# Scatter products of the expert stage in pieces of four output tiles in place of two

### Which function is being tuned?

```python
combine = jnp.sum(jax.nn.one_hot(expert_id, N_EXPERTS, dtype=jnp.float32)
                  * weight[..., None], axis=1)          # two of 32 experts for each token
def expert_block(args):
    tk, c = args
    hid = jax.nn.silu(jnp.einsum('td,edf->tef', tk, w1)) * jnp.einsum('td,edf->tef', tk, w3)
    hid = hid * c[:, :, None].astype(hid.dtype)
    return jnp.einsum('tef,efd->td', hid, w2)
...
x = x + hierarchical_moe(h2, ...)                       # D = 1024, D_EXPERT = 256
```

### What does the change do?

The scatter tiles of the second half group go to the places 2 and 4 of the next group, four at each, in place of two at each of 0, 1, 2 and 3. Those of the first half group go to 13 and 15, four at each, in place of two at each of 12 to 15. VectorE's order has its adds, `weighed`, `hidden`, `turned` and `low` moved to suit. The number of products, adds and bytes is as before, and the last half group's scatter is not touched.

```diff
@@ PE: unit(g, n)
-                    elif n < 4:
+                    elif n < 8:
                         if more and n == 0:
                             tables(g + 1)
                         elif more and n == 2:
                             turn_tables(g + 1)
-                        if g:
-                            scatter(g - 1, 1, 2 * n)
-                            scatter(g - 1, 1, 2 * n + 1)
-                    elif n < 8:
-                        pass
+                        if g and n in (2, 4):
+                            for m in range(2 * n - 4, 2 * n):
+                                scatter(g - 1, 1, m)
...
-                    elif n < 16:
-                        scatter(g, 0, 2 * n - 24)
-                        scatter(g, 0, 2 * n - 23)
+                    elif n in (13, 15):
+                        for m in range(2 * n - 26, 2 * n - 22):
+                            scatter(g, 0, m)
@@ DVE: gathered(), group 0
-                scattered(0, 0, 0, 2)
+                scattered(0, 0, 0, 4)
                 hidden(0, 3)
-                scattered(0, 0, 2, 6)
                 turned(0, 3)
                 low(0, 2)
-                scattered(0, 0, 6, 8)
+                scattered(0, 0, 4, 8)
@@ DVE: gathered(), groups 1 to 3
                     low(g - 1, 3)
-                    scattered(g - 1, 1, 0, 4)
                     if more:
                         weighed(g + 1)
+                    scattered(g - 1, 1, 0, 4)
                     hidden(g, 0)
+                    turned(g, 0)
                     scattered(g - 1, 1, 4, 8)
-                    turned(g, 0)
...
                     turned(g, 2)
-                    scattered(g, 0, 0, 2)
+                    scattered(g, 0, 0, 4)
                     hidden(g, 3)
-                    scattered(g, 0, 2, 6)
                     turned(g, 3)
                     low(g, 2)
-                    scattered(g, 0, 6, 8)
+                    scattered(g, 0, 4, 8)
```

### What did one profiled run look like?

The page is one execution under the profiler, slowest core; times in us unless marked ns, Lnnn a source line. Parts: engine busy times, 40 slices in busy tenths (PEclk is TensorE's granted clock), DMA queues, the critical chain, the costliest instruction groups (busy, mean ns, idle before and its releaser), DMA issues.

```text
span 1830.5 us, 23234 instructions
## 1 busy us (share of the span) xinstructions
PE 1781.0 (97%) x8651; PEld 1329.4 (73%) x8651; DVE 888.1 (49%) x1330; ACT 589.1 (32%) x1109; POOL 782.7 (43%) x638
## 2 busy tenths in 40 slices
PE   9999999999999899999999899999999999999999
PEld 6887767777888444443788687776788878888887
DVE  4222875557653343332633969997458352212211
ACT  3223445545233111111332355554462322212220
POOL 4454443344441100000341478887826545544542
PEclk9999999999998899999999999999999999999999
DMA  6222222224343899999523232221254322232221
GB/s 232 93 81 92 81 81 70 87 87 161 97 133 127 297 375 388 389 409 390 199 93 127 81 127 75 70 70 64 99 185 154 107 80 102 92 103 93 92 93 46
DMA packets 81896, 266.36 MB, mean 146 GB/s; under 512 B 8320, under 2 KB 9344, under 8 KB 81792
## 3 DMA queue, kind: packets, MB, share of 16 engines
q1 hardware_dynamic: 65760, 231.36, 35.3%
q10 hardware_dynamic: 13728, 25.17, 3.8%
q0 software_dynamic: 2304, 8.39, 1.3%
HBM read 248.11 MB, written 16.78 MB: 145 GB/s over the span
## 4 chain that ended last, share of the span: by engine, by line
PE 82%; DVE 11%; DMA 4%; ACT 2%; issue 1%; POOL 0%; SPq 0%; ACTq 0%; DVEq 0%; POOLq 0%
PE psum L616 79%; DVE root L2062 3%; DMA more<-stream 2%; DVE area L2078 1%; PE psum L987 1%; DVE area_r L2054 1%; DMA ring<-stream 1%; DVE area_r L2023 1%; ACT root L1530 1%; PE psum L1369 1%; PE psum L752 1%; DVE area L2063 1%; DVE area_r L2022 1%; DVE area L2641 1%; DVE area L2137 1%
## 5 line engine op out<-in xcount | busy, mean ns | idle before, releaser
L616 PE MATMUL psum<-area_r,ring_hi 128*128 128x512 f32 (+1 forms) x3168 | 988.2, 393 | 4.9 <-ACT root L1530 1.4
L494 POOL TENSOR_TENSOR ring_lo<-ring,ring_hi 128x512 fp32r<-128x512 f32 x436 | 594.2, 1386 | 805.1 <-ACT ring_hi L1530 800.5
L616 PEld LDWEIGHTS psum<-area_r,ring_hi 128*128 128x128 f32 x3168 | 588.5, 189 | 133.4 <-issue 14.9
L616 PE MATMUL psum<-area_r,ring_lo 128*128 128x512 f32 (+1 forms) x1584 | 616.3, 389 | 0.0
L1530 ACT ACTIVATE ring_hi<-ring 128x1024 fp32r<-128x1024 f32 x218 | 229.9, 1058 | 560.8 <-PE psum L616 522.4
L616 PEld LDWEIGHTS psum<-area_r,ring_lo 128*128 128x128 f32 x1584 | 298.5, 188 | 62.7
L1530 ACT ACTIVATE area<-psum 128x512 f32<-128x512 f32 (+3 forms) x258 | 126.7, 517 | 255.1 <-PE psum L752 74.2
L616 PE MATMUL psum<-area 128*64 128x128 f32 (+7 forms) x864 | 116.2, 341 | 2.1 <-ACT rt L1530 0.8
L2062 DVE RECIPROCAL root<-root 128x512 f32<-128x512 f32 (+1 forms) x30 | 94.1, 3137 | 36.9 <-ACT root L1530 36.9
L616 PE MATMUL psum<-ring,area 128*64 128x512 f32 (+1 forms) x416 | 106.3, 608 | 2.1 <-DMA ring<-stream 1.5
L2023 DVE TENSOR_TENSOR area_r<-area,area_r 128x512 fp32r<-128x512 f32 x90 | 105.6, 1174 | 3.1
(11 more groups left out here) (240 smaller groups left out, 1652.8 us busy)
## 6 DMA issues: line engine op xcount, KB each, us to landing
ring<-stream SPq DMA_DIRECT2D x324, 512.0 KB, 3.5
more<-stream SPq DMA_DIRECT2D x48, 1024.0 KB, 9.5
gates<-root ACTq DMA_DIRECT2D x24, 256.0 KB, 2.0
area<-gates SPq DMA_DIRECT2D x24, 256.0 KB, 5.7
gates<-area ACTq DMA_DIRECT2D x16, 256.0 KB, 2.3
area<-gates ACTq DMA_DIRECT2D x16, 256.0 KB, 5.5
area<-xT SPq DMA_DIRECT2D x8, 256.0 KB, 4.8
area<-xT ACTq DMA_DIRECT2D x8, 256.0 KB, 3.5
```

Of the source, the lines that this page charges most:

```text
L494: ins = nc.gpsimd.tensor_tensor(ring_lo[:, c % RS, n], ring[:, c % R, n], ring_hi[:, c % RS, n].bitcast(F32), ALU.subtract)
L616: return nc.tensor.matmul(out, lhsT, rhs, start=first, stop=last)
```

### How fast was the old version?

| What | Value |
|---|---|
| median of 3 runs | 1823.26 us (1823.11 to 1824.73) |
| span of the profiled execution | 1830.5 us |
| PE, PEld, DVE, ACT, POOL busy over the span | 97%, 73%, 49%, 32%, 43% |
| bytes read from HBM over the span | 248.11 MB |
| start to start, scatter products inside one piece | 0.23 us |
| DMA share and rate, 700 to 720 us | 1.03, 411 GB/s |
| DMA share and rate, 820 to 840 us | 0.99, 372 GB/s |
| PE waits for the `more` ring's loads, 655 to 890 us | 3.0 us in 4 waits |
| PE waits for VectorE's adds (L2412), 655 to 890 us | 0.9 us in 1 wait |

### What did the forecast say?

TensorE's order of products and the weight stream were taken to bound the expert stage almost equally. For PE, 4.5 - 1.4 - 2.4 = 0.7 us gained, given back where the stream is full; forecast 1822.7 us, range 1818.8 to 1826.0.

### What happened to the run time?

Run time stayed within half a per cent, up by 0.30%.

| What | Before | After |
|---|---|---|
| median | 1823.68 us of 7 runs (1823.11 to 1828.43) | 1830.45 us of 7 runs (1826.73 to 1832.89) |
| ratio to the kernel before | 1 | 1.0030, 95% interval 1.0018 to 1.0041 |
| span of the profiled execution | 1830.5 us | 1831.2 us (a run of 1832.89 us) |

The change made the kernel slower, by 0.3%. The interval of the ratio amounts to 3.3 to 7.5 us, and the medians are 6.8 us apart. The forecast was 1822.7 us, from 1818.8 to 1826.0.

What follows compares the result with a forecast made beforehand.

Steps and rivals of the forecast that it cites:

- The passages: Between expert and scatter products on TensorE: about 0.35 us saved per piece, 14 fewer, 4.9 us, about 4.5 us after place 0.
- Third tiles: Third tile in a row waits for the first one's add: about 0.1 us with the signal, 14 times, 1.4 us.
- The wait at place 15: At place 15 the adds come behind `low`, so TensorE waits about 0.6 us, four times, 2.4 us.
- The strongest way to be slower: Longer pieces release ring slots in bursts; the full stream leaves a hole, TensorE waits some 1 us per group: 1827 us.
- the stream gives back some of TensorE's gain: Where the weight stream is full (DMA share 1.03 between 860 and 880 us), even PE's 0.7 us gain is given back.

### Why was the prediction wrong?

The forecast was 1822.7 us: a gain on TensorE of 4.5 us from fewer passages between expert and scatter products, less 1.4 us for the third tile of each piece of four, which must wait until VectorE has added the first one, and less 2.4 us for longer waits of the same kind at place 15, the last scatter place of each group. The kernel took 1830.45 us beside 1823.68 us, 0.3% more than before.

The main cause is one wait of TensorE in the last expert group: 5.77 us in the middle of place 15's piece, with a granted clock of 0.50 (1.2 GHz) behind it. This piece holds tiles 4 to 7, and tile 6 needs the add of tile 4. The new order of VectorE puts the adds of tiles 4 and 5 behind `low`, the split of pair 2's results. In the last group `low` waits for ScalarE's copy of these results (`yt_hi`), and ScalarE first copies two weight chunks of the next layer, which waited for their loads until 868.09 us of the trace, 4.35 us after TensorE had begun the piece at 863.74 us. The numbers that show it: with the adds of tiles 4 and 5 ahead of `low` again in the last group alone, and everything else as changed, the kernel took 1822.48 us; with the adds behind `low` as the only difference to the kernel before, it took 1831.68 us beside 1824.37. The chain can also be cut at ScalarE: its copy of the results put ahead of the two weight copies gave 1821.87 us with the change and nothing (1824.65 us) without it.

Point by point:

- **The passages.** It was said that a passage costs about 0.35 us and that 14 fewer save 4.5 us. The two passages that the tables keep would take off 0.7 us and leave 4.2; and the four third tiles at place 15 are priced twice, in the 1.4 us and in the 2.4. The two slips nearly cancel. Nothing speaks against the size of a passage: pieces still begin with a product of 0.50 us in place of 0.39, though the same 0.50 us also stands behind a bank wait inside a piece. The Trainium skill, "TensorEngine Tiling (Array Packing)", section "Key Properties", says that "Changing tiling mode (not just tile) drains the TensorE". The expert products use half the array's columns each (128*64) and the scatter products all of them (128*128), and the trace agrees that a passage between them costs time (about 0.15 us ahead of a piece's first product, 0.11 us in it); that the drain is what costs it was not tried.
- **Third tiles.** 0.1 us each was said; one read from the trace, at place 13, costs 0.13 us.
- **The wait at place 15: this step failed.** It was priced from group 0 at "about 0.6 us, four times, 2.4 us". In groups 0 to 2 the wait is 0.45, 0.45 and 0.46 us, less than forecast. In the last group the same wait is 5.77 us. ScalarE's order there differs from the other groups', with two weight copies ahead of `yt_hi`, and the prediction looked at ScalarE's order for no group. The kernel before already shows it: ScalarE's `yt_hi` for pair 2 starts at 875.63 us there, 4.15 us after the turn of pair 3 at 871.48, where in group 0 of the same trace the two start at 671.98 and 671.83.
- **The clock.** No term stood for it. The eight products after the wait start 0.43 us apart and not 0.23, which is 8 x 0.20 = 1.6 us, and the next sixteen take 4.10 us and not 3.65. With 5.77 us that makes 7.8 us. The kernel before waits 0.92 us for the same chain at its last scatter, which leaves 6.9 us, beside the 6.6 us by which the stretch from group 2's turn of pair 2 to the norm grew. The Trainium skill, "TensorE: Matmul & The Clock Gate", section "Why this matters for your kernels", warns of drops in the middle of a kernel after idle gaps between bursts of products; the trace agrees, with the granted clock at 0.50 between 870 and 875 us and scatter products at 0.63 us.
- **The gain of the earlier groups.** From the turn of pair 2 in group 0 to that in group 2 the changed kernel is 3.1 us shorter, where passages and waits as forecast leave 4 x 0.64 - 8 x 0.1 - 2 x 0.6 = 0.6 us for these four half groups (4.5 us over seven is 0.64 each). The kernel before has two waits for the `more` ring's loads there, 1.16 and 0.70 us, which the changed one hasn't. It is hardly chance: all three kernels with the old places at 0 to 3 have two such waits in this stretch (1.9, 1.5 and 1.5 us together), and the four with pieces of four at 2 and 4 have none. The prediction had no term for them. The remaining 1.2 us is left for the passages, less the waits for banks; no run separates these. With the places 2 and 4 alone changed the stretch was as short (133.85 us), so the gain comes from there and none from 13 and 15.
- **The strongest way to be slower.** Bursts of released ring slots were named, at 1827 us, which is about half of the loss. The mechanism was wrong too: with TensorE's order untouched and only two adds moved back the loss was gone, and with pieces of four at the places 2 and 4 alone the kernel took 1821.65 us beside 1824.60.

That the stream gives back some of TensorE's gain fits the traces, though no run tried it: from the turn of pair 3 in group 2 to that in the last group, with DMA shares up to 1.03, the kernels before and after take 62.36 and 62.24 us. The two further kernels that have all the changed places, and in which only the order around the wait in the last group was altered, take 63.33 and 63.47 us there, so in that stretch nothing was gained.

### What carries over to other kernels?

Before an instruction is moved behind another in an engine's order, follow what the other waits for in every group of the loop, the last above all: there the next stage's work (here two weight copies that stand waiting for loads) is often put in, and a price read in group 0 doesn't hold. A producer's wait travels through each in-order queue, here from the load to ScalarE to VectorE to TensorE. A share of busy time can't show such a wait (97% before and after); the stretch in which the span grew and its longest wait do. When work is moved, take such a stretch between points that have the same work ahead of them in both kernels: measured from the turn of pair 3 in group 2, the last stretch here would seem to grow by 9.0 us and not 6.6, because two moved tiles and their short wait fall into it.

### What did the runs show that was not expected?

The in-order queues carried a load's lateness over three engines: the load landed at about 868.09 us, `yt_hi` followed at 869.05, `low` at 869.66, the add at 870.87 and TensorE at 871.60, 3.5 us after the load. The Trainium skill, "PSUM — Partial Sum Buffer", section "Engine vs sequencer instructions", says that ScalarE's and VectorE's queues are strictly first in, first out; the trace agrees, with the results of pair 2 complete at about 863.6 us and their copy begun at 869.05.

Executions of one kernel spread more than the first three runs let one think: the kernel before took 1816.73 to 1832.65 us over 31 runs, with a median of 1824.37 us, against 1823.11 to 1824.73 us in the first three. A difference of two single spans says nothing at this size; the lengths between the same instructions inside the stage repeated far better in the first stretch (134.21, 134.22 and 134.25 us from the turn of pair 2 in group 0 to that in group 2, in three kernels with the same places), and within about 1.2 us later, from group 2 to the last group.
